# A hybrid decoder layer: a new order of work on every engine in the mixing stage

## The diff under test

The lists of all engines are set anew from the third round on to the first group of the feed-forward stage: TensorE's, and to match it ScalarE's, VectorE's, GpSimd's and that of the DMA queue. Every call stands in the new lists as often as in the old ones, but for two more table loads of ScalarE; what differs is the order and the banks. Where the old lists were written out, nine rounds of four tiles are now one loop. In TensorE's list a round of four tiles has its twelve `fx`, `fy` and `pv` groups in eight runs: three times an `fy` directly ahead of a `pv`, once two `fx`, and four alone. Over the whole list the half-array groups stand in 139 runs instead of 189; 40 neighbours in them are a score group beside a value group (none before), 13 are two score groups (3 before). In the crossing, the last gates and branch groups are spread among the first products in another way.

```diff
--- before.py
+++ after.py
@@ -689,139 +689,94 @@
...
-        vhg(35, 0); br(5, 7, 2); gate(6, 7, 6); aqkv(38, 0); br(6, 7, 2); o(35, 6); st(35, 7); fx(35, 4)
-        gate(7, 7, 0); qf(2, 9, 2); br(7, 7, 0); fy(35, 4); A(36, 6); vhg(36, 2); fx(36, 4); qf(3, 9, 0); wout(29, 6)
-        pv(35, 4); aqkv(39, 0); o(36, 6); wout(30, 2); st(36, 7); fy(36, 4); gate(0, 8, 0); fx(37, 4); vhg(37, 2)
-        pv(36, 4); aqkv(40, 0); wout(31, 2); A(37, 6); fy(37, 4); A(38, 7); gate(1, 8, 0); br(0, 8, 2); wout(32, 6)
-        o(37, 5); br(1, 8, 0); qf(0, 10, 2); st(37, 6); A(39, 7); vhg(38, 0); gate(2, 8, 2); pv(37, 4); br(2, 8, 0)
-        gate(3, 8, 2); aqkv(41, 0); br(3, 8, 6); fx(38, 4); gate(4, 8, 2); o(38, 6); st(38, 7); br(4, 8, 0); fy(38, 4)
-        qf(1, 10, 2); gate(5, 8, 0); pv(38, 4); br(5, 8, 2); vhg(39, 0); gate(6, 8, 2); aqkv(42, 6); br(6, 8, 0)
-        o(39, 5); st(39, 4); gate(7, 8, 2); fx(39, 6); br(7, 8, 0); qf(2, 10, 2); fy(39, 4); A(40, 6); wout(33, 0)
-        vhg(40, 2); pv(39, 4); wout(34, 0); o(40, 6); st(40, 7); aqkv(43, 2); qf(3, 10, 0); fx(40, 4); wout(35, 2)
-        fy(40, 4); gate(0, 9, 6); vhg(41, 0); pv(40, 4); aqkv(44, 2); wout(36, 6); A(41, 5); br(0, 9, 0); fx(41, 4)
-        gate(1, 9, 2); fy(41, 4); o(41, 6); br(1, 9, 0); st(41, 7); qf(0, 11, 2); pv(41, 4); A(42, 7); aqkv(45, 0)
-        vhg(42, 2); gate(2, 9, 0); gate(3, 9, 6); br(2, 9, 0); fx(42, 4); o(42, 6); st(42, 7); gate(4, 9, 2)
-        br(3, 9, 0); fy(42, 4); qf(1, 11, 2); br(4, 9, 0); A(43, 6); pv(42, 4); gate(5, 9, 2); vhg(43, 0); br(5, 9, 2)
-        gate(6, 9, 6); aqkv(46, 0); br(6, 9, 2); o(43, 6); st(43, 7); fx(43, 4); gate(7, 9, 0); qf(2, 11, 2)
-        br(7, 9, 0); fy(43, 4); A(44, 6); vhg(44, 2); fx(44, 4); qf(3, 11, 0); wout(37, 6); pv(43, 4); aqkv(47, 0)
...
-        st(64, 7); pv(64, 4); br(7, 14, 2); gate(0, 15, 0); wout(57, 2); wout(58, 0); wout(59, 2); gate(1, 15, 0)
-        wout(60, 2); br(0, 15, 0); gate(2, 15, 6); br(1, 15, 0); br(2, 15, 2); gate(3, 15, 0); br(3, 15, 2)
-        gate(4, 15, 0); br(4, 15, 2); product(0, 0, 0); gate(5, 15, 6); gate(6, 15, 2); br(5, 15, 6); product(0, 0, 1)
-        product(0, 0, 2); br(6, 15, 6); product(0, 0, 3); product(0, 0, 4); product(0, 0, 5); product(0, 0, 6)
-        gate(7, 15, 6); product(1, 0, 0); br(7, 15, 2); product(1, 0, 1); product(1, 0, 2); product(1, 0, 3)
-        product(1, 0, 4); wout(61, 0); wout(62, 2); wout(63, 0); wout(64, 2); product(1, 0, 5); product(1, 0, 6)
-        product(2, 0, 0); product(2, 0, 1); product(2, 0, 2); product(2, 0, 3); product(2, 0, 4); product(2, 0, 5)
-        product(2, 0, 6); product(3, 0, 0); product(3, 0, 1); product(3, 0, 2); product(3, 0, 3); product(3, 0, 4)
-        product(3, 0, 5); product(3, 0, 6); product(4, 0, 0); product(4, 0, 1); product(4, 0, 2); product(4, 0, 3)
...
+        for g in range(2, 11):
+            gate(6, g, 0); gate(7, g, 2); br(6, g, 0); fy(4 * g + 7, 4); pv(4 * g + 6, 6); aqkv(4 * g + 10, 2)
+            fy(4 * g + 8, 4); br(7, g, 0); A(4 * g + 8, 5); qf(2, g + 2, 2); vhg(4 * g + 8, 0); wout(4 * g + 1, 6)
+            pv(4 * g + 7, 4); aqkv(4 * g + 11, 2); o(4 * g + 8, 6); wout(4 * g + 2, 0); fx(4 * g + 8, 4)
+            st(4 * g + 8, 7); qf(3, g + 2, 2); wout(4 * g + 3, 0); fy(4 * g + 9, 4); pv(4 * g + 8, 6)
+            aqkv(4 * g + 12, 2); gate(0, g + 1, 0); wout(4 * g + 4, 2); br(0, g + 1, 0); A(4 * g + 9, 6)
+            fx(4 * g + 9, 4); A(4 * g + 10, 7); vhg(4 * g + 9, 2); gate(1, g + 1, 0); o(4 * g + 9, 6); br(1, g + 1, 2)
+            qf(0, g + 3, 0); st(4 * g + 9, 7); gate(2, g + 1, 2); vhg(4 * g + 10, 0); br(2, g + 1, 2)
+            fy(4 * g + 10, 4); pv(4 * g + 9, 6); gate(3, g + 1, 0); aqkv(4 * g + 13, 2); br(3, g + 1, 6)
+            o(4 * g + 10, 5); gate(4, g + 1, 0); st(4 * g + 10, 4); qf(1, g + 3, 2); br(4, g + 1, 0)
+            fx(4 * g + 10, 4); fx(4 * g + 11, 6); gate(5, g + 1, 2); A(4 * g + 11, 6); vhg(4 * g + 11, 0)
+            br(5, g + 1, 2); st(4 * g + 11, 6); o(4 * g + 11, 7)
...
+        br(4, 14, 2); st(63, 6); o(63, 7); gate(5, 14, 0); pv(63, 4); br(5, 14, 2); gate(6, 14, 0); vhg(64, 2)
+        br(6, 14, 0); fx(64, 4); gate(7, 14, 6); o(64, 5); br(7, 14, 0); gate(0, 15, 2); pv(64, 6); wout(57, 0)
+        wout(58, 2); wout(59, 0); gate(1, 15, 2); st(64, 6); wout(60, 0); br(0, 15, 2); gate(2, 15, 6); br(1, 15, 0)
+        br(2, 15, 2); product(0, 0, 0); product(0, 0, 1); product(0, 0, 2); product(0, 0, 3); product(0, 0, 4)
+        gate(3, 15, 6); product(0, 0, 5); product(0, 0, 6); product(1, 0, 0); br(3, 15, 6); gate(4, 15, 2)
+        gate(5, 15, 0); br(4, 15, 2); product(1, 0, 1); product(1, 0, 2); product(1, 0, 3); product(1, 0, 4)
+        gate(6, 15, 0); br(5, 15, 2); product(1, 0, 5); gate(7, 15, 0); br(6, 15, 2); product(1, 0, 6)
+        product(2, 0, 0); product(2, 0, 1); br(7, 15, 6); product(2, 0, 2); product(2, 0, 3); product(2, 0, 4)
+        product(2, 0, 5); wout(61, 6); product(2, 0, 6); product(3, 0, 0); wout(62, 6); wout(63, 2); wout(64, 0)
+        product(3, 0, 1); product(3, 0, 2); product(3, 0, 3); product(3, 0, 4); product(3, 0, 5); product(3, 0, 6)
+        product(4, 0, 0); product(4, 0, 1); product(4, 0, 2); product(4, 0, 3); product(4, 0, 4); product(4, 0, 5)
...
@@ -1216,217 +1171,155 @@
...
+        for g in range(2, 11):
+            R(4 * g + 8); tanhG(6, g, 0); tanhG(7, g, 2); EY_(4 * g + 7, 4); table("L"); rdn1(4 * g + 6, 6)
+            rdn2(4 * g + 6); EY_(4 * g + 8, 4); va_(4 * g + 10, 2); table("T"); tanhqf(2, g + 2, 2); table("L")
+            lnf(2, g + 2); vb_(4 * g + 8, 0); table("T"); thg_(4 * g + 8, 0); r(4 * g + 1, 6); table("L")
+            rdn1(4 * g + 7, 4); exps(2, g + 2); rdn2(4 * g + 7); sq(4 * g + 8, 6); va_(4 * g + 11, 2); r(4 * g + 2, 0)
+            hbf_(4 * g + 15); hbf_(4 * g + 16); EX_(4 * g + 8, 4); table("T"); tanhqf(3, g + 2, 2); R(4 * g + 9)
+            table("L"); lnf(3, g + 2); r(4 * g + 3, 0); rdn1(4 * g + 8, 6); exps(3, g + 2); rdn2(4 * g + 8)
+            EY_(4 * g + 9, 4); va_(4 * g + 12, 2); table("T"); tanhG(0, g + 1, 0); r(4 * g + 4, 2); EX_(4 * g + 9, 4)
+            vb_(4 * g + 9, 2); thg_(4 * g + 9, 2); hbf_(4 * g + 17); tanhG(1, g + 1, 0); sq(4 * g + 9, 6)
+            hbf_(4 * g + 18); tanhqf(0, g + 3, 0); table("L"); lnf(0, g + 3); R(4 * g + 10); table("T")
+            tanhG(2, g + 1, 2); exps(0, g + 3); vb_(4 * g + 10, 0); thg_(4 * g + 10, 0); EY_(4 * g + 10, 4)
+            table("L"); rdn1(4 * g + 9, 6); rdn2(4 * g + 9); table("T"); tanhG(3, g + 1, 0); va_(4 * g + 13, 2)
+            sq(4 * g + 10, 5); tanhG(4, g + 1, 0); R(4 * g + 11); tanhqf(1, g + 3, 2); table("L"); lnf(1, g + 3)
+            EX_(4 * g + 10, 4); EX_(4 * g + 11, 6); exps(1, g + 3); table("T"); tanhG(5, g + 1, 2); vb_(4 * g + 11, 0)
+            thg_(4 * g + 11, 0); sq(4 * g + 11, 7)
...
@@ -1845,169 +1738,110 @@
...
+        for g in range(2, 11):
+            merge(6, g, 0); rope(4 * g + 10, 2); ao(4 * g + 6, 6); merge(7, g, 0); mask(4 * g + 8, 5); q2(2, g + 2, 2)
+            scan(2, g + 2); gn(4 * g + 8, 0); rope(4 * g + 11, 2); ao(4 * g + 7, 4); Dd_(2, g + 2); kd_(2, g + 2)
+            sse(4 * g + 8); qd_(2, g + 2); upd(4 * g + 8, 7); og_(4 * g + 8, 6); decay(4 * g + 9); q2(3, g + 2, 2)
+            scan(3, g + 2); rope(4 * g + 12, 2); ao(4 * g + 8, 6); kd_(3, g + 2); Dd_(3, g + 2); qd_(3, g + 2)
+            lnst(4 * g + 17); lnag(4 * g + 17); lnst(4 * g + 18); lnA(4 * g + 17); mask(4 * g + 9, 6)
+            mask(4 * g + 10, 7); merge(0, g + 1, 0); lnB(4 * g + 17); lnag(4 * g + 18); lnA(4 * g + 18)
+            gn(4 * g + 9, 2); lnB(4 * g + 18); merge(1, g + 1, 2); sse(4 * g + 9); upd(4 * g + 9, 7)
...
```

More of the change, by code:

```diff
@@ L696, in tensor @@
[L696 to L705, removed]
@@ new lines, in tensor @@
+        st(2, 6); fx(3, 4); o(2, 7); aqkv(6, 2); qkp(5, 0); kp(4, 6); fy(3, 4); qf(3, 1, 0); ogp(2, 6); vhg(3, 2)
+        qkp(6, 6); A(4, 5); pv(3, 4); aqkv(7, 0); o(3, 6); st(3, 7); gate(0, 0, 2); qkp(7, 0); vhg(4, 0); ogp(3, 6)
+        fy(4, 4); qf(0, 2, 2); o(4, 6); st(4, 7); fx(4, 4); qf(1, 2, 0); kp(5, 7); fx(5, 4); vhg(5, 2); A(5, 7)
+        kp(6, 6); ogp(4, 5); A(6, 7); gate(1, 0, 0); pv(4, 4); fy(5, 6); aqkv(8, 2); o(5, 6); st(5, 7); kp(7, 7)
+        qkp(8, 2); vhg(6, 0); pv(5, 4); fx(6, 6); aqkv(9, 2); br(0, 0, 0); ogp(5, 6); st(6, 7); fy(6, 4)
@@ new lines, in tensor @@
+        st(12, 4); wout(6, 2); aqkv(15, 0); wout(7, 2); fy(13, 4); pv(12, 6); aqkv(16, 0); A(13, 5); wout(8, 2)
+        fx(13, 4); fy(14, 6); gate(0, 2, 0); vhg(13, 2); br(0, 2, 0); gate(1, 2, 6); o(13, 5); br(1, 2, 0)
+        qf(0, 4, 2); st(13, 6); A(14, 7); vhg(14, 0); gate(2, 2, 2); pv(13, 4); fx(14, 6); br(2, 2, 0); gate(3, 2, 2)
+        aqkv(17, 0); br(3, 2, 6); o(14, 5); gate(4, 2, 2); st(14, 6); qf(1, 4, 0); br(4, 2, 2); A(15, 6); fx(15, 4)
+        gate(5, 2, 0); vhg(15, 2); br(5, 2, 6); st(15, 5); o(15, 4)
@@ new lines, in tensor @@
```

(81 more changed lines are left out.)

1134 lines of the change are left out of this document (391 added, 743 removed).

## What the kernel has to compute

```python
def swa_sink_attention(q_raw, k_raw, v_raw, sinks, pos):
...
    qb = q.reshape(B, NB, BLOCK, ATT_KV_HEADS, G, HEAD_DIM)
    kb = k.reshape(B, NB, BLOCK, ATT_KV_HEADS, HEAD_DIM)
...
    s_band = jnp.einsum('bnqhgd,bnkhd->bnhgqk', qb, k_band) * scale
    s_meta = jnp.einsum('bnqhgd,bmhd->bnhgqm', qb, k_meta) * scale
    s_band = jnp.where(band_ok[None, :, None, None], s_band, neg)
    s_meta = jnp.where(meta_ok[None, :, None, None], s_meta, neg)
...
    p = jax.nn.softmax(jnp.concatenate([s_meta, s_band, sink], axis=-1), axis=-1)
...
    o = (jnp.einsum('bnhgqm,bmhd->bnqhgd', p_meta, v_meta)
         + jnp.einsum('bnhgqk,bnkhd->bnqhgd', p_band, v_band))
    return o.reshape(B, P, ATT_QW).astype(q_raw.dtype)
...
    for l in range(DEPTH):
        proj = h @ w_in[l]                                   # single combined input projection
        hq, hf, hi, hg, aq, ak, av, gates = jnp.split(proj, split_idx, axis=-1)
        y_hg = hgrn2_mixer(hq, hf, hi, hg, lbs[l], hg_norm_g[l], valid) @ w_branch_hg[l]
        y_att = swa_sink_attention(aq, ak, av, attn_sinks[l], pos) @ w_branch_attn[l]
        g_hg, g_att = jnp.split(jax.nn.sigmoid(gates), N_BRANCH, axis=-1)
        mix = (g_hg * y_hg + g_att * y_att) @ w_out[l]
        h = layer_norm(ALPHA * h + mix, ln1_g[l], ln1_b[l])
        a, u = jnp.split(h @ w_ffn_in[l], 2, axis=-1)
        h = layer_norm(ALPHA * h + (jax.nn.silu(a) * u) @ w_ffn_out[l], ln2_g[l], ln2_b[l])
    return h[:, BLOCK:]
```

## Where the time went without the edit

| What | Value |
|---|---|
| Time, median of 3 runs | 3502.76 us (3494.9 to 4164.63) |
| Profiled execution, its own time | 3492.0 us |
| Its span (slowest of 8 cores) | 3490.5 us |
| TensorE busy | 3365.0 us (96%) |
| VectorE / ScalarE / GpSimd busy | 68% / 49% / 50% |
| Chain that ended last: share of TensorE | 86% |
| TensorE busy in 0 to 250 us | 179.35 us |
| TensorE busy in 250 to 500 us | 245.26 us |
| TensorE busy in 1750 to 2000 us (crossing into the feed-forward stage) | 236.65 us |
| `fx` matmuls, 64 rows, 256 columns | 254 records, 25.0 us busy |
| `fy` matmuls, 64 rows, 256 columns | 254 records, 26.7 us busy |

### Profiler output for the unedited kernel

One profiled execution on the slowest core, in us unless ns is written; L12 is line 12 of the kernel. 1 busy time (PEld: TensorE's weight loads), 2 busy tenths in 40 slices (PEclk: granted clock), 3 DMA queues, 4 the chain that ended last, 5 costly groups with the idle time before them and its releaser, 6 DMA issues.

```text
span 3490.5 us, 54495 instructions; the slowest of 8 cores (3470.3 to 3490.5 us)
## 1 busy us (share of the span) xinstructions
PE 3365.0 (96%) x17105; PEld 1576.3 (45%) x17445; DVE 2362.1 (68%) x3582; ACT 1718.6 (49%) x2831; POOL 1756.0 (50%) x1707
## 2 busy tenths in 40 slices
PE   3899999999999999999989999999999999999998
PEld 2444444444444444444434444444444444444444
DVE  7766657666666666645676776858778586756555
ACT  5875766666666666676544143241423324132240
POOL 3645446555555555423457274563736546364360
PEclk9999999999999999999999999999999999999999
DMA  9879988888988898755998876748668585745342
GB/s 231 167 169 227 213 205 198 214 220 215 222 204 208 211 213 223 198 155 141 271 270 270 229 221 186 238 163 243 200 191 244 166 238 188 210 160 158 132 137 79
DMA packets 445722, 700.57 MB, mean 201 GB/s; under 512 B 258210, under 2 KB 290610, under 8 KB 444740
## 3 DMA queue, kind: packets, MB, share of 16 engines
q1 hardware_dynamic: 416484, 638.86, 63.8%
q0 software_dynamic: 28960, 58.21, 10.7%
HBM read 513.43 MB, written 168.56 MB: 195 GB/s over the span
## 4 chain that ended last, share of the span: by engine, by line
PE 86%; DMA 5%; issue 3%; DVE 3%; POOL 1%; ACT 1%; SPq 1%; DVEq 0%; POOLq 0%; ACTq 0%
PE ps L662 27%; PE ps L684 17%; PE ps L596 12%; PE ps L441 6%; PE ps L617 6%; PE ps L397 5%; PE ps L629 5%; PE ps L324 3%; PE ps L326 1%; DMA h<-r_scr 1%; PE ps L579 1%; PE ps L583 1%; DMA xA<-x 1%; PE ps L552 1%; PE ps L532 1%
## 5 line engine op out<-in xcount | busy, mean ns | idle before, releaser
L662 PE MATMUL ps<-sA,wr 128*128 128x512 bf16 x3447 | 786.1, 380 | 4.0 <-ACT tA L1181 0.2
L684 PE MATMUL ps<-wfo,gT 128*128 128x512 bf16 x2759 | 607.1, 379 | 3.0
L662 PEld LDWEIGHTS ps<-sA,wr 128*128 128x128 bf16 x3520 | 345.1, 98 | 418.5 <-issue 5.6
L596 PE MATMUL ps<-hT,ring 128*128 128x512 bf16 x1980 | 460.4, 382 | 15.0 <-DMA ring<-wgb_bf 6.1
L684 PEld LDWEIGHTS ps<-wfo,gT 128*128 128x128 bf16 x2816 | 275.5, 98 | 332.2
L1181 ACT COPY tA<-ps 128x512 f32<-128x512 f32 x176 | 103.2, 586 | 616.6 <-PE ps L662 616.6
L662 PE MATMUL ps<-hA,wr 128*128 128x512 bf16 x1382 | 335.0, 382 | 17.4 <-DVE gT L1795 14.1
L2237 POOL TENSOR_TENSOR tA<-tA,tC 128x512 f32<-128x512 f32 x176 | 232.2, 1319 | 208.0 <-ACT tC L1189 206.7
L2255 POOL TENSOR_TENSOR gT<-tC,tB 128x512 bf16<-128x512 f32 x176 | 248.9, 1414 | 134.3 <-ACT tC L1203 134.1
L596 PEld LDWEIGHTS ps<-hT,ring 128*128 128x128 bf16 x2048 | 196.8, 98 | 247.8 <-issue 26.9
L891 ACT ACT_TABLE_LOAD x226 | 290.0, 1283 | 5.1 <-PEq L85 1.1
(11 more groups left out here) (220 smaller groups left out, 5872.1 us busy)
## 6 DMA issues: line engine op xcount, KB each, us to landing
wr<-wfi_bf SPq DMA_DIRECT2D x352, 448.0 KB, 4.2
ring<-wgb_bf SPq DMA_DIRECT2D x128, 768.0 KB, 6.7
h<-h_scr SPq DMA_DIRECT2D x64, 512.0 KB, 7.1
h<-r_scr POOLq DMA_DIRECT2D x64, 512.0 KB, 9.1
h_scr<-h SPq DMA_DIRECT2D x64, 512.0 KB, 6.1
hr<-h_scr SPq DMA_DIRECT2D x64, 512.0 KB, 5.7
y_out<-zb SPq DMA_DIRECT2D x64, 512.0 KB, 4.3
r_scr<-xB SPq DMA_DIRECT2D x59, 512.0 KB, 7.2
```

Of the source, the lines that this page charges most:

```text
L596: inst = e.matmul(ps[:, b + k, :], ring[:, r, kc * 256 + k * 128:kc * 256 + (k + 1) * 128], hT[g % 3][:, kc, :], start=kc == 0, stop=kc == 7)
L662: inst = e.matmul(ps[:, b + at, :], wr[n % NW][:, c // 2, c % 2, m, :], src[:, c0 + c, :], start=k < 4 and c == 0, stop=c == 3, skip_group ...
L684: inst = e.matmul(ps[:, b + n, :], gT[j][:, h * 512 + s * 128:h * 512 + (s + 1) * 128], wfo[:, j, n * 512:(n + 1) * 512], start=j == 0, st ...
```

## Measured

New time over old: 1.0127, so slower.

The changed kernel is slower: against the kernel before on the same chip the ratio is 1.0127 (95% interval 1.0075 to 1.018), about 44 us on 3497. The others took 3534.64, 3536.44 and 3552.92 us.) The profiled execution spans 3533.1 us on its slowest core, 3497.6 on its fastest; before it was 3490.5 and 3470.3.

The account below looks back on a forecast made before the run. TensorE was taken to bound the kernel where the change acts. Joints were to win 6 us, the crossing 4, steady idle time hardly anything; the stated sum was 12 us less, giving 3490 us, range 3472 to 3512.

Parts of the forecast that it names:

- TensorE bounds the stage: Where the change acts, TensorE was taken as the bound: busy 248.1 of 250 us, VectorE and ScalarE two thirds.
- Each way into and out of a run of half-array groups: On TensorE: going in costs 0.10 us, coming out 0.11, about 0.2 us per run; 189 runs become 139.
- a joint of a score group and a value group: On TensorE, 40 new joints, 64 rows beside 64 columns: 8 us if no switch, nothing if full; with score-score, 6 taken.
- The crossing into the feed-forward stage wins 4 us: At the crossing 13.4 us of 250 are idle; gate and branch groups between first products may win 4 us.
- Steady idle time is 1.9 us in 250: In the steady stretch TensorE idles 1.9 us in 250, so hardly anything to win there.
- Sum: 12 us less: Whole kernel: 12 us less in total, predicted 3490 us; chance of staying within 2% 0.96.
- 8 us are taken as won: In the rival's sum, 28 us of added waiting is set against 8 us won by the change.
- The strongest way to the other side: Rounds of four tiles: 2 us new waiting each, 28 us over 14, about 3523 us; no chance of its own.

## Afterwards

### Why the prediction was wrong

The cause of the slowdown, outright: in each steady round of four tiles the new order puts the last two of four output projections 11 us apart, where the old order had 14.5 around its slowest store, and lets the value and gate projections of the recurrence use the second one's PSUM pair 2.8 us after it ends. ScalarE can empty that pair only when the store of the projection before has landed out of the one staging buffer, 10.7 to 14.0 us after its copy in eight rounds of the slowest core. TensorE waits there seven to nine times, 7.8 to 24.5 us a core and 17.4 in the mean, where it had not waited before, and after the longer waits works at the 1.2 GHz level for some us. With the buffer split into two halves, half of the columns left out and nothing moved in the lists, this wait was gone on all cores and the kernel ran at 1.0022 times the time before (0.9982 to 1.0061) instead of 1.0127. Up to some 6 us of that may come from the smaller transfers, by which the crossing was shorter. Over 32 cores of four kernels with the new order in the steady part, that part grew by 1.6 us for each us that TensorE waited there for the copy or for VectorE, from the time it had before. Another 5.8 us were lost ahead of the first output projection; what took them was not followed up.

Point by point:

- *TensorE bounds the stage, and the other engines are only two thirds busy.* True, but a share of busy time said nothing of the slack between a copy, its store and the next copy. This chain has a latency, not a load.
- *Each way into and out of a run of half-array groups costs 0.1 us, and joining groups saves up to 0.2.* The costs were right. Of a joint of a score group and a value group it said 0.2 us if it needs no switch and nothing if it needs a full one, and took a value between; both cases were wrong. A score group ahead of a value group takes 0.34 us, the same as ahead of whole-array work, so such a joint saves the way in of the second group, about 0.1 us; two score groups take 0.55 us together and save 0.2. By count that is 40 x 0.1 + 10 x 0.2 = 6 us, the number forecast, by luck. Yet an undisturbed round of four tiles takes 104.6 us (read where the buffer was split, on the fastest core) against 104.75 (half of two old rounds, 209.5), so only 0.15 us of the 0.5 a round is seen. Gaps of 0.17 to 0.26 us ahead of some `qf` and `gate` groups, which the old order had not, take back most of the rest. Over some twelve rounds that is about 2 us.
- *The crossing into the feed-forward stage wins 4 us.* It won 0.7 us, 219.9 to 219.2 in the mean of the cores, -4.1 to +6.8 us by core. With an eighth or a half of the bytes in the stores it took 212.3 and 213.0 us; whether that gain needs the new order was not tested.
- *Steady idle time is 1.9 us in 250, hardly anything to win.* This is the step that failed. It asked what idle time could be won and not what the new order could add. The sum had no term for new waits; measured were 17.4 us of the wait for the copy a core, and a steady part 27.7 us longer (mean of eight cores; 43 on core 6, the slowest of after), besides 5.8 us ahead of the first output projection.
- *Sum: 12 us less.* The terms given are 6 and 4, which make 10; no row gives the other 2, and elsewhere 8 us are taken as won. Neither changes the outcome.
- *The strongest way to the other side: 2 us of new waiting a round, about 3523 us.* The right kind and the nearest forecast, but named at the wrong places (a value group for its exponentials, a gate for its ring slot), priced without the matmuls at half clock, and given too little weight. Measured was 17.4 us of waiting a core, in single waits of up to 4.9 us, and some 1.6 us of time for each of them with the slow matmuls behind.

The place could have been found beforehand. On the slowest core of before ScalarE's copy had waited 31.1 us, 13 times in all, for the store out of its one buffer xB; on another core a store landed 13.7 us after its issue; and the order in the diff shows `vhg(4g+9, 2)` with only four groups (`br`, `A`, `fx`, `A`) between it and `wout(4g+4, 2)`, in the same bank.

### What to carry to other kernels

When an order is set anew, list for each single staging buffer the time from a copy to the landing of its store, and hold against it the distance to the next copy plus the time until that copy's source is needed; an engine that waits there off the path marks a chain with no slack left. Price a new wait of TensorE at more than its length, here at some 1.6 times. Where several in-order lists meet at one spot, a step moved ahead in one pushes back a step in another, and the step pushed back may itself take longer there: three repairs that moved single entries (the store ahead of two loads, the merge ahead of statistics, and both) all made the kernel slower, by ratios of 1.0189 to 1.0229 against 1.0127. And a test that makes transfers smaller also moves other parts of the kernel, so compare it part by part.
